# A decoder trunk on one core: front part of each layer reordered, gelu arguments on VectorE, y2's low part and pair banks moved

### What does this kernel compute?

```python
def trunk_layer(x, pos, conv_prev, h0, lp, paged=None):
    h = rms_norm(x, lp['attn_norm'])
    z = h @ lp['w_in']                       # xr, cq, ckv, kpe, u, v, gates
    y_rg, h_last, conv_new = rglru_branch(xr, conv_prev, h0, pos, ...)
    q = (rms_norm(cq, lp['q_a_norm']) @ lp['w_uq']).reshape(bsz, t, MLA_HEADS, QK_HEAD)
    q_nope = rms_norm(q[..., :QK_NOPE], lp['q_nope_norm'])
    q_pe = rope(rms_norm(q[..., QK_NOPE:], lp['q_rope_norm']), pos)
    latent = rms_norm(ckv, lp['kv_a_norm'])
    k_pe = rope(rms_norm(kpe, lp['k_rope_norm']), pos)
    y_at = mla_prompt(...) if paged is None else mla_sample(...)   # 16 pages of 128 per sequence
    y_cm, v_rows = sgu_branch(jax.nn.gelu(u), jax.nn.gelu(v), ...)
    ...                                      # gates * projections, w_out, residual, SwiGLU FFN
def rglru_branch(...):
    ...
    a = jnp.exp(log_a)
    mult = jnp.sqrt(-jnp.expm1(2.0 * log_a))
```

### What was edited?

In `project` the order of ScalarE, VectorE and TensorE is changed: the norms of the queries come ahead of the logarithms of the recurrence, the rotary part of the queries (its scaling, its rotation and its sum) goes from behind the scan to ahead of it, units 17 and 18 are split earlier, unit 16 later, and `kstat` is computed ahead of `abs_mm`. The clamp with 1e-30 is taken out, and the logarithm has a bias of 2e-30 in its place. The two gelu arguments go from GpSimd (two operations each) to VectorE (one each), with the constant moved into the scale of Tanh. The low part of y2 goes behind `normalised(7)`. The output banks of the four head pairs are 4, 6, 7, 5 in place of 4, 5, 6, 7, and ScalarE reads all four pairs behind the last head. The new tokens' scores use bank 3 in place of bank 2, and their copy follows `normalised(0)`. GpSimd sends the last recurrence rows later, and the spatial rows have a signal of their own. In the first round of the gates ScalarE's gate functions follow the splits and page rows by one place.

```diff
-GELU_C = float(np.sqrt(2.0 / np.pi))
+GELU_C = float(np.sqrt(2.0 / np.pi)) * 0.044715
+GELU_A = 1.0 / 0.044715
+PAIR_BANK = (4, 6, 7, 5)
...
 GpSimd
-            gelu_argument(0, va)
...
-            (hlast, convn sent; ident_r, mask_r copied)
             pool.wait_ge(qpe_ready.sem, qpe_ready.at(l, 1))
...
                 nc.gpsimd.tensor_copy(qpz[rows].rearrange(...)[:, r], qpe[rows])
             pool.drain().then_inc(qpz_ready.sem, 1)
+            (ident_r, mask_r copied; hlast, convn sent)
...
-            gelu_argument(1, ua)
...
 TensorE, project
+            pe.wait_ge(qn_ready.sem, qn_ready.at(l, 2))
+            for j in range(2):
+                pe.wait_ge(bank_free[4 + j].sem, banks.take(l, 4 + j))
+                mm(PS[:, 4 + j, 0:T], cst("rot"), qpe[:, j, :], start=True, stop=True).then_inc(qrot_mm.sem, 1)
             (var_mm)
+            (kstat)
             (abs_mm)
-            (kstat)
-            (the rotation of qpe)
...
 TensorE, prompt attention
             def values(h):
-                ob = 4 + h // 2
+                ob = PAIR_BANK[h // 2]
...
 ScalarE, project
-            split(l, 13)
-            act.wait_ge(cscaled.sem, cscaled.at(l, 2))
-            A(lat_hi[:], lat[:], ACT.Copy).then_inc(chi.sem, 1)
-            split(l, 14)
-            act.wait_ge(params.sem, params.at(l, 1))
-            recurrence_tanh(0)
...
+            split(l, 13)
+            act.wait_ge(params.sem, params.at(l, 1))
+            recurrence_tanh(0)
+            act.wait_ge(cscaled.sem, cscaled.at(l, 2))
+            A(lat_hi[:], lat[:], ACT.Copy).then_inc(chi.sem, 1)
+            split(l, 14)
+            split(l, 15)
+            recurrence_tanh(1)
+            query_tile(0, 1)
+            query_tile(1, 2)
+            act.wait_ge(z_scaled.sem, z_scaled.at(l, 13))
+            A(ge[:], va[:], ACT.Square).then_inc(gsq.sem, 1)
+            query_tile(2, 3)
+            query_tile(3, 0)
+            recurrence_tanh(2)
+            split(l, 16)
+            rotary_query_tile(0, 1)
+            rotary_query_tile(1, 2)
+            recurrence_tanh(3)
...
             act.wait_ge(garg.sem, garg.at(l, 1))
             A(ge[:], ge[:], ACT.Tanh, scale=GELU_C).then_inc(gth.sem, 1)
+            split(l, 17)
+            split(l, 18)
...
             root(tmp8[:, 4:8, :]).then_inc(qrs.sem, 1)
+            root(tmp8[:, 0:2, :]).then_inc(qrs.sem, 1)
+            act.wait_ge(gelu.sem, gelu.at(l, 1))
+            A(ge[:], mu[:], ACT.Ln, bias=ones[:, 0:1])
+            A(mu[:], mu[:], ACT.Ln, scale=2.0, bias=tiny_t)
...
 ScalarE, prompt attention
                 A(pT[:, h % 2, :], PS[:, 2 + h % 2, 0:384], ACT.Copy).then_inc(ps_pT.sem, 1)
                 release(2 + h % 2)
-                if h == 6:
-                    act.wait_ge(y2_ready.sem, y2_ready.at(l, 1))
-                    pair_hi(0)
-                    pair_hi(1)
-            pair_hi(2)
-            pair_hi(3)
+            act.wait_ge(y2_ready.sem, y2_ready.at(l, 1))
+            for j in range(4):
+                pair_hi(j)
...
 VectorE, project
+            dve.wait_ge(gsq.sem, gsq.at(l, 1))
+            V.scalar_tensor_tensor(ge[:], ge[:], GELU_A, va[:], ALU.add, ALU.mult).then_inc(garg.sem, 1)
...
-            V.tensor_scalar_max(mu[:], mu[:], 1e-30).then_inc(lru_clamped.sem, 1)
...
+            (qpe scaled, rotated and summed here, ahead of the scan, in place of behind it)
             for j in range(4):
                 V.tensor_tensor_scan(ti[:, j, :], tr[:, j, :], ti[:, j, :], 0.0, ALU.mult, ALU.add)
...
 VectorE, prompt attention
             masked_max(0)
             masked_max(1)
-            (snew copied from bank 2)
             normalised(0)
+            (snew copied from bank 3)
             masked_max(2)
             normalised(1)
+            dve.wait_ge(gsq.sem, gsq.at(l, 2))
+            V.scalar_tensor_tensor(ge[:], ge[:], GELU_A, ua[:], ALU.add, ALU.mult).then_inc(garg.sem, 1)
             spatial_sums(l)
...
-            dve.wait_ge(y2h.sem, y2h.at(l, 1))
-            lo(y2_lo[:], va[:], y2_hi[:]).then_inc(y2_ready.sem, 1)
             normalised(6)
             normalised(7)
+            dve.wait_ge(y2h.sem, y2h.at(l, 1))
+            lo(y2_lo[:], va[:], y2_hi[:]).then_inc(y2_ready.sem, 1)
             for j in range(4):
                 pair_lo(l, j)
```

More of the change, by code:

```diff
@@ L63 @@
                           ("cos", T), ("sin", T), ("mask", 384), ("fold", 128)))
-BANK_USES = [35, 36, 35, 34, 12, 17, 16, 10]
+BANK_USES = [35, 36, 34, 34, 12, 17, 16, 11]
 def build_program(nc, ins, outs):
@@ L200, in build_program @@
     eps_t = small[:, 47:48]
-    srs = sp_[:, 0, 0:T]
+    tiny_t = small[:, 46:47]
+    srs = wk_raw[:].rearrange("p k j c -> p (k j c)")[:, 0:T]
     def cst(name):
@@ L302, in build_program @@
     q_zeroed = Signal("query_rows_zeroed", 1)
-    qpz_ready = Signal("query_rotary_heads_ready", 2)
+    qpz_ready = Signal("query_rotary_heads_and_mask_ready", 3)
     wk_ready = Signal("wk_split", 1)
@@ L373, in build_program @@
     down_mm = Signal("down_done", 7)
-    out_sent = Signal("outputs_sent", 16 * 5)
+    out_sent = Signal("outputs_sent", 16 * 4)
+    rows_sent = Signal("spatial_rows_sent", 16)
     def unit_at(c, i=0, step=0):
@@ L554, in _ @@
         sp.wait_ge(out_sent.sem, DEPTH * out_sent.per_layer)
+        sp.wait_ge(rows_sent.sem, DEPTH * rows_sent.per_layer)
     @block.gpsimd
@@ L673, in _ @@
             pool.drain().then_inc(qpz_ready.sem, 1)
+            pool.wait_ge(abs_mm.sem, abs_mm.at(l, 1))
+            pool.sem_inc(waits_passed, 1)
+            nc.gpsimd.tensor_copy(ident_r[:], cst("ident"))
+            pool.drain()
+            nc.gpsimd.tensor_copy(mask_r[:], cst("mask")).then_inc(qpz_ready.sem, 1)
+            pool.drain()
+            pool.wait_ge(lru_h.sem, lru_h.at(l, 1))
+            pool.sem_inc(waits_passed, 1)
+            pool.dma_start(outs["hlast"][bass.ds(l, 1)].rearrange("o p k t -> p (o k) t"), hlast[:]).then_inc(out_sent.sem, 16)
+            pool.dma_start(outs["convn"][bass.ds(l, 1)].rearrange("o p k b t -> p (o k) b t"), convn[:]).then_inc(out_sent.sem, 16)
             pool.wait_ge(y0_ready.sem, y0_ready.at(l, 1))
@@ L678, in _ @@
             pool.dma_start(wv[:], ins["wv"][bass.ds(l, 1)].rearrange("o p a b -> p (o a) b")).then_inc(wv_in.sem, 16)
-            gelu_argument(1, ua)
             pool.wait_ge(vln.sem, vln.at(l, 1))
             pool.sem_inc(waits_passed, 1)
-            pool.dma_start(outs["vrows"][bass.ds(l, 1)].rearrange("o p k t -> p (o k) t"), va[:, :, SEQ:T]).then_inc(out_sent.sem, 16)
+            pool.dma_start(outs["vrows"][bass.ds(l, 1)].rearrange("o p k t -> p (o k) t"), va[:, :, SEQ:T]).then_inc(rows_sent.sem, 16)
             pool.wait_ge(sn_copied.sem, sn_copied.at(l, 1))
+            pool.sem_inc(waits_passed, 1)
+            pool.wait_ge(ps_prob.sem, ps_prob.at(l, 2))
             pool.sem_inc(waits_passed, 1)
@@ L914, in project @@
             grouped(PS[:, 6, 0:T], ones[:], [ge[:, j, :] for j in range(4)]).then_inc(var_mm.sem, 1)
+            pe.wait_ge(kT_copied.sem, kT_copied.at(l, 4))
+            for j in range(4):
+                pe.wait_ge(bank_free[j].sem, banks.take(l, j))
+                last = mm(PS[:, j, 0:T], cst("blk64"), ksq[:, j, :], start=True, stop=True)
+            last.then_inc(kstat.sem, 1)
             pe.wait_ge(attw_in.sem, attw_in.at(l, 32))
@@ L923, in project @@
             last.then_inc(abs_mm.sem, 1)
[L925 to L934, removed]
         def spatial_and_attention_inputs(l):
@@ L958, in spatial_and_attention_inputs @@
             pe.wait_ge(kT_ready.sem, kT_ready.at(l, 1))
-            pe.wait_ge(bank_free[2].sem, banks.take(l, 2))
-            pe.wait_ge(qpz_ready.sem, qpz_ready.at(l, 2))
-            mm(PS[0:TS, 2, :], kpe[:, SEQ:T], qpz[:, :, SEQ:T], start=True, stop=False)
+            pe.wait_ge(bank_free[3].sem, banks.take(l, 3))
+            pe.wait_ge(qpz_ready.sem, qpz_ready.at(l, 3))
+            mm(PS[0:TS, 3, :], kpe[:, SEQ:T], qpz[:, :, SEQ:T], start=True, stop=False)
             for j in range(4):
-                last = mm(PS[0:TS, 2, 128 * j:128 * j + 128], kT[:, j, SEQ:T], qz[:, 2 * j:2 * j + 2, SEQ:T],
+                last = mm(PS[0:TS, 3, 128 * j:128 * j + 128], kT[:, j, SEQ:T], qz[:, 2 * j:2 * j + 2, SEQ:T],
                           start=False, stop=j == 3)
@@ L1009, in prompt_attention @@
             v_transposed(l, 1, 5)
-            v_transposed(l, 2, 3)
+            v_transposed(l, 2, 7)
             pe.wait_ge(vp_ready.sem, vp_ready.at(l, 2))
@@ L1423, in query_tile, with rotary_query_tile @@
                 release(bank)
-            split(l, 13)
-            act.wait_ge(cscaled.sem, cscaled.at(l, 2))
-            A(lat_hi[:], lat[:], ACT.Copy).then_inc(chi.sem, 1)
-            split(l, 14)
-            act.wait_ge(params.sem, params.at(l, 1))
-            recurrence_tanh(0)
[L1431 to L1442, removed]
+            def rotary_query_tile(m, bank):
                 if m < 1:
```

(71 more changed lines are left out.)

25 lines of the change are left out of this document (removed).

### Where does the old version spend its time?

How to read it: one execution, slowest core, us unless ns; L and a number is a source line. 1 busy time by engine, 2 the same in 40 slices (tenths; PEclk the granted TensorE clock), 3 DMA queues, 4 the chain that set the end, 5 groups by cost and what they waited for, 6 DMA issues and landing times. The chain is left out here.

```text
span 1619.4 us, 33228 instructions
## 1 busy us (share of the span) xinstructions
PE 1573.2 (97%) x10860; PEld 1522.0 (94%) x10860; DVE 1061.5 (66%) x1619; ACT 885.0 (55%) x1612; POOL 532.2 (33%) x667
## 2 busy tenths in 40 slices
PE   7998999999999999999999989999999999999999
PEld 7877999999899999999998779999998999999999
DVE  6586767777555766664375867677775647666633
ACT  5676676667533454443357766766774344544432
POOL 3742367776520000000048413777675000000000
PEclk9999999999999999999999999999999999999999
DMA  7331455554544444444453314555535344444443
GB/s 269 117 106 40 130 183 157 161 158 125 157 141 146 146 154 144 154 147 154 143 192 96 103 57 135 184 156 162 161 115 172 125 156 146 148 149 151 147 150 116
DMA packets 114690, 232.90 MB, mean 144 GB/s; under 512 B 12881, under 2 KB 78706, under 8 KB 114450
## 3 DMA queue, kind: packets, MB, share of 16 engines
q1 hardware_dynamic: 112178, 223.13, 44.4%
q0 software_dynamic: 2400, 8.36, 1.5%
HBM read 228.98 MB, written 2.46 MB: 143 GB/s over the span
## 5 line engine op out<-in xcount | busy, mean ns | idle before, releaser
L1760 DVE TENSOR_TENSOR w_lo<-raw,w_hi 128x1024 fp32r<-128x1024 f32 x258 | 319.4, 1240 | 236.9 <-ACT w_hi L1303 234.5
L1303 ACT ACTIVATE w_hi<-raw 128x1024 fp32r<-128x1024 f32 x258 | 272.0, 1056 | 336.4 <-PE PS L808 322.3
L808 PE MATMUL PS<-h_hi,w_hi 128*128 128x320 f32 x1360 | 427.4, 314 | 9.8 <-DVE h_lo L1787 8.8
L808 PE MATMUL PS<-h_hi,w_lo 128*128 128x320 f32 x1360 | 422.6, 311 | 0.0
L808 PE MATMUL PS<-h_lo,w_hi 128*128 128x320 f32 x1360 | 422.3, 311 | 0.0
L808 PEld LDWEIGHTS PS<-h_hi,w_hi 128*128 128x128 f32 x1360 | 257.5, 189 | 14.2 <-issue 7.9
L808 PEld LDWEIGHTS PS<-h_lo,w_hi 128*128 128x128 f32 x1360 | 257.4, 189 | 0.8
L808 PEld LDWEIGHTS PS<-h_hi,w_lo 128*128 128x128 f32 x1360 | 257.2, 189 | 0.0
L1303 ACT ACTIVATE ksqp<-PS 128x512 f32<-128x512 f32 x256 | 153.2, 599 | 160.1 <-PE PS L1053 158.0
L1053 PE MATMUL PS<-comb_hi,lt_hi 128*128 128x288 f32 x1024 | 239.9, 315 | 0.0
L2106 DVE TENSOR_REDUCE kss<-ksqp 128x8 f32<-128x512 f32 x256 | 174.2, 682 | 99.3 <-ACT ksqp L1303 98.6
(11 more groups left out here) (317 smaller groups left out, 2678.5 us busy)
## 6 DMA issues: line engine op xcount, KB each, us to landing
raw<-in_stream SPq DMA_DIRECT2D x258, 512.0 KB, 3.5
tpage<-in_tcache SPq DMA_DIRECT2D x256, 192.0 KB, 2.4
rrow<-in_rcache SPq DMA_DIRECT2D x256, 128.0 KB, 2.5
x<-in_xT SPq DMA_DIRECT2D x2, 640.0 KB, 5.7
sbias<-in_sbias POOLq DMA_DIRECT2D x2, 640.0 KB, 7.1
out_yT<-x SPq DMA_DIRECT2D x4, 320.0 KB, 2.2
const<-in_consts SPq DMA_DIRECT2D x1, 1088.0 KB
wgate<-in_wgate POOLq DMA_DIRECT2D x2, 512.0 KB, 5.0
```

What stands on the lines that cost most here:

```text
L808: done = mm(out, w[:, slot, c], a, start=first and n == 0 and m == 0, stop=last and n == len(pairs) - 1 and m == 2)
L1303: return nc.scalar.activation(out, in_, func, **kw)
L1760: V.tensor_tensor(w_lo[:, s, :], raw[:, s, :], f(w_hi[:, s, :]), ALU.subtract).then_inc(lo_done.sem, 1)
```

### How long did it take before?

| | |
|---|---|
| median of 3 runs | 1627.45 us (1622.06 to 1631.64) |
| the profiled execution | 1621.21 us, span 1619.4 us |
| PE busy | 1573.2 us (97%) |
| PE weight load busy | 1522.0 us (94%) |
| DVE busy | 1061.5 us (66%) |
| ACT busy | 885.0 us (55%) |
| POOL busy | 532.2 us (33%) |
| HBM traffic | 228.98 MB read, 2.46 MB written, 143 GB/s |

### Did it help?

The kernel now needs 1.5% less time.

| | before | after |
|---|---|---|
| median | 1625.51 us (4 runs, 1622.06 to 1631.64) | 1601.68 us (4 runs, 1598.09 to 1602.03) |
| ratio, with 95% interval | | 0.9853 [0.9828, 0.9879] |
| profiled execution | 1621.21 us, span 1619.4 us | 1601.49 us, span 1599.7 us |

The account below looks back on a forecast made before the run. TensorE, busy 97% of the span, was taken as the bound. Per layer 3 + 0.5 + 0.7 + 1.3 - 0.5 = 5.0 us, 10 us in two, less 1 us: 9 us, so 1618.5 us, 8 times in 10 between 1610 and 1629 us.

Parts of the forecast that it names:

- the bound: Whole kernel: TensorE, busy for 97% of the span, bounds it, so only what shortens its few gaps counts.
- The reordering of ScalarE may put a new wait ahead of unit 14 or the query statistics: I take 0.5 us: Front part, from 60 us on: ScalarE, busy 17.42 of 20 us, may add a wait; 0.5 us per layer lost.
- The way to the other side: Front part: late splits, scan, key norms cost TensorE 7 us per layer, attention's end gains 2; 1637 us; slower by over 0.5%: 0.10.
- The gelu arguments go to VectorE, where no wait of TensorE hangs on them; I count nothing.: Front part: moving the gelu arguments to VectorE affects no wait of TensorE; nothing counted.
- The copy of the new tokens' scores: Way to head 0: this 0.67 us copy leaves the path, a gain of 0.7 us per layer.
- TensorE was nearly always busy there: After the front part: TensorE is nearly always busy, so no gain was counted there.
- The end of the attention: Last heads to first page: y2's low part and pair banks moved, queued pair reads give part back; 3 us per layer.
- 0.5 us of slow clock with it: End of the attention: slow TensorE clock avoided, 0.5 us per layer; the sum adds 0.5 beside the 3 us.
- the first page no longer waits for the last pair: First page: with pair banks moved, its matmuls at 148.54 us no longer wait for the low part begun at 147.44 us.
- The rotary queries: Projection: rotating the queries ahead of the scan removes a 1.6 us wait, for perhaps 1.3 us per layer.
- What is won there stays won: Front part: its gain lasts because TensorE is nearly always busy afterwards.
- less 1 us: Whole kernel: 1 us taken off the 10 us of two layers for gaps that come back elsewhere.

### Why was the prediction wrong?

The prediction was 1618.5 us with a range from 1610 to 1629 us and a gain of 9 us; the kernel took 1601.68 us, a gain of 23.8 us by the medians, 19.7 us by the traces. The direction and the bound were right: TensorE runs the same matmuls, and the gain is waits and slow clock taken from between them. No single edit made it. Four stages carry nearly all of the traces' 19.7 us: the projection (7.1 us from the query products to the attention inputs, 4.7 of them lost again with ScalarE's order alone put back), the end of the prompt attention (4.7 us, of which the order and the banks 2.1 us and the clock the rest), ScalarE's order in the first round of the gates (4.1 us), and the way to head 0, where the second gelu argument left GpSimd (3.4 us, 3.2 of them lost again with it alone put back). The largest single miss is the order of ScalarE in the projection.

1. **"The reordering of ScalarE may put a new wait ahead of unit 14 or the query statistics: I take 0.5 us" as a loss.** This step failed worst. The 2.4 us that TensorE missed from 60 to 80 us were read off the windows, and then only a risk was attached to them. The reordering closes most of them. With ScalarE's old order alone put back, the projection grew by 2.3 and 2.4 us in the two layers and the kernel took 1604.94 us. With VectorE's old order for unit 16 put back instead, nothing was lost (1600.85 us), although the trace before named VectorE as what ended the second of the two waits. ScalarE had stood idle for 2.85 us ahead of the high part of the latents, with a weight split, a table load and the gate functions queued behind it, and that idle time was on the path. The term should have been a gain of 2.3 us per layer and was booked as a loss of 0.5. The way to the other side, late splits, scan and key norms, cost one bank wait of 0.4 and 1.0 us.

2. **"The gelu arguments go to VectorE, where no wait of TensorE hangs on them; I count nothing."** Wrong by 1.4 to 1.9 us per layer for the second argument. No wait hangs on the argument, but GpSimd's 2.9 us instruction blocked VectorE's short ones, which lie on the way to head 0. With this argument back on GpSimd a product of two columns took 2.27 us in place of 0.17, and the kernel took 1604.99 us. The trace before had shown that product at 1.43 us. The first argument could do the same: in the kernel with the old projection it stretched a weight split of VectorE from 1.24 to 3.15 us in layer 2, and TensorE's wait ahead of the query statistics from 1.7 to 3.1 us. The copy of the new tokens' scores was priced at 0.7 us for the way to head 0, and GpSimd's mask of these scores at nothing, though it held a product of head 0 for 1.05 us in place of 0.29. With both moved and only the second argument on GpSimd, the stretch was 15.54 and 16.04 us against 15.88 and 15.84 us before: beside GpSimd's argument these moves bring next to nothing, and no run shows what they bring without it.

3. **The first round of the gates was not counted.** Its ScalarE order is in the diff, and waits of 6.4 us for the low parts of page rows stood in the trace before. Put back alone, it took the stretch to 59.59 and 60.13 us exactly as before, and the kernel to 1604.72 us. That is 2 us per layer that the sum left at zero, with the words that TensorE was nearly always busy there.

4. **The end of the attention, "3 us, 0.5 us of slow clock with it", 3.5 us in the sum.** The term was too large, and split the wrong way. From the spatial product to the first page the gain was 2.5 and 2.2 us. With the old order and banks alone put back only 1.07 us of it was lost per layer. Moving y2's low part won 1.4 us ahead of head 6, and behind the last heads 0.3 us was given back, where the pairs now queue; the first page no longer waits for the last pair, as forecast, which is worth some 0.56 us in it. The other 1.1 to 1.4 us goes with the clock, whose mean around the last heads was 0.72 and 0.77 before and stayed at 1.00 with the old order put back: two to three times the 0.5 us taken, and not the order's doing. In layer 2 of the changed kernel the fall came later, in the first page, so that its price of 1.5 us was not saved.

5. **The rotary queries, 1.3 us per layer.** The waits of 1.6 and 1.2 us went, and a bank wait of 0.4 and 1.0 us came. Of the projection's gain of 3.6 us per layer, 1.3 and 1.1 us remain when ScalarE's old order is put back. That is the size forecast, but the first gelu argument and the other moves of the projection are in it too, and no run takes the rotation alone, so the agreement may be luck.

6. **"What is won there stays won", less 1 us.** This held: the pages and all behind the first branch products changed by 0.3 us in all, the fall of the clock that moved into a page included. With the projection and the attention inputs as before, the attention and the first round kept their gains and the kernel took 1608.9 us.

The medians differ by 4 us more than the traces, and the granted clock accounts for it. The kernel before, timed 14 more times beside the experiments, took 1619.95 to 1628.74 us, with a mean granted clock of 0.997 in the shortest of these executions and of 0.992 in the longest; the four executions of the changed kernel have 0.997 to 0.999. A clock lower by 0.005 over 1620 us is some 8 us of lost cycles (an estimate), as much as lies between these executions. So the change takes falls of the clock away as well as waits. Where the additional falls stood stays open, since the one trace of the kernel before (0.996) has only four of them.

### What carries over to other kernels?

Where one engine is 97% busy, list every gap that it still has, in every stage that the diff touches, and ask of each which edit could close it; pricing only the edits that look large, and booking a reorder as a risk, missed more than half of this gain. Look for short operations whose duration is many times that of their twins: they are blocked by another engine, and moving that engine's work can pay even if nobody waits for its result. Not each one costs: in the changed kernel two weight splits of VectorE take 2.06 and 2.80 us beside GpSimd's work on the key weights, and TensorE waits for neither. What the trace names as the end of a wait may be one of two releasers that finish together, so undo them one at a time. And where the clock falls in some executions and not in others, compare stages, and only those with as many falls.

### What did the runs show of the hardware?

- VectorE's product of 128x2 fp32 values took 0.17 us alone and 1.43, 1.01, 2.27 and 2.78 us while a GpSimd tensor product of 128x1280 (2.9 us) ran; in all four cases it ended within 0.04 us of GpSimd's end. VectorE's maxima, which read PSUM, kept their 0.29 and 0.42 us beside the same instruction.
- TensorE's granted clock, 1.00 (2.4 GHz) nearly everywhere, fell in one to four short stretches per run (a mean of 0.66 to 0.81 over the 5 us around it, so part of them at 1.2 GHz). Most falls followed a wait of 1.4 to 3.1 us, but the same wait of 2.5 us passed without one when the end of the attention was put back as it was, and one fall, near 810 us in that run, came behind waits of at most 0.45 us. One fall cost 1.55 us on busy TensorE (57.83 against 56.28 us for the same stage).
- A table load of ScalarE took 1.28 us, and the next instruction began 0.01 us behind it wherever its input was there; it costs nothing where ScalarE would have waited for another engine.
